# Compact 32x32 blocks for the triangular inverse of a chunked recurrence, and both token tiles taken through its levels side by side

### What does this kernel compute?

```python
def step(S, inp):
    r_t, w_t, k_t, v_t, a_t, b_t = inp
    sa = jnp.einsum('bhvk,bhk->bhv', S, a_t)
    S = S * w_t[:, :, None, :] + sa[..., None] * b_t[:, :, None, :] + v_t[..., None] * k_t[:, :, None, :]
    y = jnp.einsum('bhvk,bhk->bhv', S, r_t)
    return S, y
```

### What does the change do?

Levels 1 to 4 keep only the 32x32 diagonal blocks. Ti, the new TTc and Y1 have 32 columns for each of the 16 heads instead of 64, and a matmul phase has 64 matmuls of 32x32 by 32 columns (four per head, one for each diagonal quarter of the array) instead of 32 matmuls of 64x64 by 64 columns. Level 5, which joins two 32x32 blocks, has 32 such matmuls; ACT spreads TTc into TTi (`expand_act`) and DVE adds the off-diagonal block. The pairs of level 0 are set with two predicated copies from PSUM instead of a product and a sum; MT is copied without its mask, that of tile 1 by ACT. The level phases of the two tiles alternate; the two gate phases of tile 1, `asq` and `bon` stand later in their engines' order, and the PSUM banks of the recurrence are dealt out anew. Some semaphores are merged and two small constants are added at the start.

```diff
-    Ti = [at(f"Ti{tt}", [P, 16, CH], F32, (100, 0)[tt]) for tt in range(TT)]
-    Y1 = [at(f"Y1{tt}", [P, 16, CH], F32, (104, 4)[tt]) for tt in range(TT)]
+    Ti = [at(f"Ti{tt}", [P, 16, LB], F32, (100, 0)[tt]) for tt in range(TT)]
+    TTc = [at(f"TTc{tt}", [P, 16, LB], F32, (102, 2)[tt]) for tt in range(TT)]
+    Y1 = [at(f"Y1{tt}", [P, 16, LB], F32, (104, 4)[tt]) for tt in range(TT)]
...
-    blocks = lambda b: pair_of(b).rearrange("p (i c) -> p i c", c=CH)
+    blocks = lambda b: bank[b].rearrange("p (i c) -> p i c", c=LB)
+    over16c = lambda x: x.unsqueeze(1).broadcast_to([P, 16, LB])
+    quarter = lambda r: slice(LB * r, LB * r + LB)
...
-    LEVEL_BANK = (0, 4)
-    X_BANK = (0, 4)
-    S_BANK = (2, 3, 6)
-    Y_BANK = 0
+    LEVEL_BANK = (0, 2)
+    X_BANK = (4, 0)
+    S_BANK = (6, 7, 6)
+    Y_BANK = 4
...
-        for tt in range(TT):
-            pool.tensor_copy(TTi[:, tt], over16(c_id[:])).then_inc(sem("level_set"), 1)
+        pool.wait_ge(sem("norm_in"), 16)
+        pool.dma_start(lnx_g[:], A["rwkv_lnx_g"][0].partition_broadcast(P)).then_inc(sem("norm_in"), 16)
+        pool.dma_start(lnx_b[:], A["rwkv_lnx_b"][0].partition_broadcast(P)).then_inc(sem("norm_in"), 16)
         pool.wait_ge(sem("rw_b"), 1)
         pool.memset(Y1[1][:], 0.0).then_inc(sem("level_set"), 1)
+        pool.tensor_copy(TTc[1][:], over16c(c_idc[:])).then_inc(sem("level_set"), 1)
+        pool.wait_ge(sem("rkba"), 5)
+        pool.tensor_copy(TTc[0][:], over16c(c_idc[:])).then_inc(sem("level_set"), 1)
...
         if li == 1:
-            pe.wait_ge(sem("made0"), 2) if tt == 0 else pe.wait_ge(sem("made1"), 4)
-        for p, s_, h_ in lockstep():
-            last = pe.matmul(bank[b + s_][half(h_), p * CH:(p + 1) * CH], MT[tt][half(h_), 8 * s_ + p, :],
-                             Ti[tt][half(h_), 8 * s_ + p, :], start=True, stop=True)
+            pe.wait_ge(*((sem("made0"), 2) if tt == 0 else (sem("mt1"), 1)))
+        for i in range(16):
+            for r in range(4) if li < 5 else (0, 2):
+                m = MT[tt][quarter(r), i, quarter(1 if li == 5 else r % 2)]
+                last = pe.matmul(bank[b][quarter(r + 1 if li == 5 else r), i * LB:(i + 1) * LB], m,
+                                 Ti[tt][quarter(r), i, :], start=True, stop=True)
         last.then_inc(sem(f"y1_{tt}"), 1)
 
     def level_d_pe(pe, tt, li):
 
-        b = LEVEL_BANK[tt]
+        b = LEVEL_BANK[tt] + 1
         pe.wait_ge(sem(f"y1c{tt}"), li)
-        for p, s_, h_ in lockstep():
-            last = pe.matmul(bank[b + 2 + s_][half(h_), p * CH:(p + 1) * CH], Y1[tt][half(h_), 8 * s_ + p, :],
-                             TTi[half(h_), tt, 8 * s_ + p, :], start=True, stop=True)
+        for i in range(16):
+            for r in range(4) if li < 5 else (1, 3):
+                last = pe.matmul(bank[b][quarter(r - 1 if li == 5 else r), i * LB:(i + 1) * LB],
+                                 Y1[tt][quarter(r), i, :], TTc[tt][quarter(r), i, :], start=True, stop=True)
         last.then_inc(sem(f"dl{tt}"), 1)
...
-        pe.wait_ge(sem(f"made{tt}"), 3)
-        pe.wait_ge(sem(f"y1c{tt}"), 5)
-        pe.wait_ge(sem("mixed"), N_AB - R0)
+        if tt == 0:
+            pe.wait_ge(sem("made0"), 3)
+            pe.wait_ge(sem("made1"), 3)
+            pe.wait_ge(sem("mixed"), N_AB - R0)
+        else:
+            pe.wait_ge(sem("made1"), 2)
+            pe.wait_ge(sem("tt0"), 6)
...
-        pe.wait_ge(sem("rw_g"), 1)
-        gate_pe(pe, 0, 1, 4)
         level_y_pe(pe, 0, 1)
         pe.wait_ge(sem("x_out"), 16)
-        pe.wait_ge(sem("rw_g"), 2)
+        pe.wait_ge(sem("rw_g"), 1)
         product_pe(pe, 1, 0)
         level_d_pe(pe, 0, 1)
+        gate_pe(pe, 0, 1, 2)
+        level_y_pe(pe, 0, 2)
+        pe.wait_ge(sem("rw_g"), 2)
+        level_y_pe(pe, 1, 1)
+        level_d_pe(pe, 0, 2)
+        level_d_pe(pe, 1, 1)
+        pe.wait_ge(sem("mt1"), 1)
+        pe.wait_ge(sem("made1"), 1)
+        product_pe(pe, 0, 1)
+        level_y_pe(pe, 0, 3)
+        level_y_pe(pe, 1, 2)
+        level_d_pe(pe, 0, 3)
+        level_d_pe(pe, 1, 2)
+        pe.wait_ge(sem("made0"), 4)
+        product_pe(pe, 1, 1)
+        level_y_pe(pe, 0, 4)
+        level_y_pe(pe, 1, 3)
+        level_d_pe(pe, 0, 4)
+        level_d_pe(pe, 1, 3)
         decay_pe(pe, 0, 0)
         pe.wait_ge(sem("ex"), 7)
-        level_y_pe(pe, 0, 2)
-        pe.wait_ge(sem("made1"), 2)
-        product_pe(pe, 0, 1)
-        level_d_pe(pe, 0, 2)
-        gate_pe(pe, 1, 0, 0)
-        pe.wait_ge(sem("rw_g"), 3)
-        level_y_pe(pe, 0, 3)
-        pe.wait_ge(sem("made0"), 4)
-        product_pe(pe, 1, 1)
-        level_d_pe(pe, 0, 3)
-        gate_pe(pe, 1, 1, 0)
-        pe.wait_ge(sem("rw_g"), 4)
-        level_y_pe(pe, 0, 4)
-        level_d_pe(pe, 0, 4)
-        level_y_pe(pe, 1, 1)
+        level_y_pe(pe, 0, 5)
+        level_y_pe(pe, 1, 4)
+        level_d_pe(pe, 0, 5)
+        level_d_pe(pe, 1, 4)
         decay_pe(pe, 1, 0)
-        pe.wait_ge(sem("ex"), 8)
-        level_y_pe(pe, 0, 5)
-        level_d_pe(pe, 1, 1)
-        level_d_pe(pe, 0, 5)
-        level_y_pe(pe, 1, 2)
 
         x_first_pe(pe, 0)
+        level_y_pe(pe, 1, 5)
         s_first_pe(pe, 0)
         u_pe(pe, 0)
-        level_d_pe(pe, 1, 2)
+        level_d_pe(pe, 1, 5)
         s_last_pe(pe, 0)
-        level_y_pe(pe, 1, 3)
+        pe.wait_ge(sem("ex"), 8)
+        gate_pe(pe, 1, 0, 0)
         x_state_pe(pe, 1)
         s_state_pe(pe, 1)
-        level_d_pe(pe, 1, 3)
         u_pe(pe, 1)
-        level_y_pe(pe, 1, 4)
+        gate_pe(pe, 1, 1, 1)
         s_last_pe(pe, 1)
-        level_d_pe(pe, 1, 4)
         y_first_pe(pe, 0)
-        level_y_pe(pe, 1, 5)
         y_state_pe(pe, 1)
-        level_d_pe(pe, 1, 5)
-
+
+        pe.wait_ge(sem("rw_g"), 4)
...
         x_out_of(act, 1)
-        gate_out(act, 0, 1, 4)
+        level_matrix_act(act, 1)
+        gate_out(act, 0, 1, 2)
+        act.activation(asq[:], za[:, :, 0:AW], ACT.Square).then_inc(sem("a_sq"), 1)
+        expand_act(act, 0)
         decay_out(act, 0, 0, dec)
+        decay_out(act, 1, 0, dec)
+        x_out_act(act, 0)
+        expand_act(act, 1)
+        u_out_act(act, 0)
         gate_out(act, 1, 0, 0)
-        gate_out(act, 1, 1, 0)
-        decay_out(act, 1, 0, dec)
-        act.activation(asq[:], za[:, :, 0:AW], ACT.Square).then_inc(sem("a_sq"), 1)
-        x_out_act(act, 0)
-        u_out_act(act, 0)
         x_out_act(act, 1)
         u_out_act(act, 1)
+        gate_out(act, 1, 1, 1)
...
+    def level_matrix_act(act, tt):
+
+        act.wait_ge(sem(f"prod{tt}"), 1)
+        act.activation(MT[tt][:], product_half(tt, 0, 0), ACT.Copy).then_inc(sem("mt1"), 1)
+
+    def expand_act(act, tt):
+
+        act.wait_ge(sem(f"tt{tt}"), 5)
+        for e, col in ((0, 5), (1, 0)):
+            act.activation(TTi[:, tt, :, quarter(e)], TTc[tt][:], ACT.Copy,
+                           scale=first_half[:, col:col + 1]).then_inc(sem("spread"), 1)
...
-        product_dve(dve, 0, 0, 0)
-        product_dve(dve, 0, 0, 1)
         dve.wait_ge(sem("level_set"), 4)
         level_set_dve(dve, link, 0)
+        level_matrix_dve(dve, 0)
+        product_dve(dve, 0, 0, 1)
         mix_dve(dve, link, LAST)
         level_y_dve(dve, 0, 1)
-        product_dve(dve, 1, 0, 0)
         level_d_dve(dve, 0, 1)
+        level_set_dve(dve, link, 1)
         product_dve(dve, 1, 0, 1)
+        level_y_dve(dve, 0, 2)
+        level_y_dve(dve, 1, 1)
         mix_sum_dve(dve, LAST)
-        level_y_dve(dve, 0, 2)
-        level_set_dve(dve, link, 1)
         level_d_dve(dve, 0, 2)
+        level_d_dve(dve, 1, 1)
         product_dve(dve, 0, 1, 0)
+        level_y_dve(dve, 0, 3)
+        level_y_dve(dve, 1, 2)
         product_dve(dve, 0, 1, 1)
-        level_y_dve(dve, 0, 3)
         level_d_dve(dve, 0, 3)
+        level_d_dve(dve, 1, 2)
         product_dve(dve, 1, 1, 0)
         level_y_dve(dve, 0, 4)
+        level_y_dve(dve, 1, 3)
         product_dve(dve, 1, 1, 1)
         level_d_dve(dve, 0, 4)
-        level_y_dve(dve, 1, 1)
+        level_d_dve(dve, 1, 3)
         level_y_dve(dve, 0, 5)
-        level_d_dve(dve, 1, 1)
+        level_y_dve(dve, 1, 4)
+        level_d_dve(dve, 0, 5)
+        level_d_dve(dve, 1, 4)
+
+        x_out_dve(dve, 0)
+        level_y_dve(dve, 1, 5)
+        u_out_dve(dve, 0)
+        level_d_dve(dve, 1, 5)
+        st_dve(dve, 0)
         dve.wait_ge(sem("bonus"), 2)
         dve.tensor_reduce(bon[:], heads4(rkr[:]), AX.X, ALU.add).then_inc(sem("bon"), 1)
-        level_d_dve(dve, 0, 5)
-        level_y_dve(dve, 1, 2)
-
-        x_out_dve(dve, 0)
-        u_out_dve(dve, 0)
-        level_d_dve(dve, 1, 2)
-        st_dve(dve, 0)
-        level_y_dve(dve, 1, 3)
         x_out_dve(dve, 1)
-        level_d_dve(dve, 1, 3)
         u_out_dve(dve, 1)
         subln_sum_dve(dve, link)
-        level_y_dve(dve, 1, 4)
         st_dve(dve, 1)
-        level_d_dve(dve, 1, 4)
         subln_rms_dve(dve, link)
-        level_y_dve(dve, 1, 5)
```

(96 more changed lines are left out.)

### What does the profiler show before the change?

The page is one execution under the profiler, slowest core; times in us unless marked ns, Lnnn a source line. Parts: engine busy times, 40 slices in busy tenths (PEclk is TensorE's granted clock), DMA queues, the critical chain, the costliest instruction groups (busy, mean ns, idle before and its releaser), DMA issues.

```text
span 2501.7 us, 34091 instructions
## 1 busy us (share of the span) xinstructions
PE 2468.9 (99%) x14237; PEld 2079.1 (83%) x14237; DVE 1539.6 (62%) x1984; ACT 1196.9 (48%) x1593; POOL 151.2 (6%) x173
## 2 busy tenths in 40 slices
PE   9999999999999999999999999999999999999998
PEld 7888778888888888888888978888888888888886
DVE  5556775766556556456566778666546546556565
ACT  6445432565345345344455555555435445344453
POOL 4000324100000000000100000000000000000000
PEclk9999999999999999999999999999999999999999
DMA  8556512655555555555554654445555555565554
GB/s 277 185 183 210 178 32 70 219 195 185 197 185 186 199 187 185 194 192 195 185 197 145 209 168 152 157 167 190 195 187 186 194 193 185 189 195 187 194 192 144
DMA packets 225150, 454.41 MB, mean 182 GB/s; under 512 B 7897, under 2 KB 16407, under 8 KB 223723
## 3 DMA queue, kind: packets, MB, share of 16 engines
q1 hardware_dynamic: 219165, 430.63, 52.6%
q0 software_dynamic: 3936, 18.59, 2.2%
q10 hardware_dynamic: 1902, 3.07, 0.4%
HBM read 446.57 MB, written 2.10 MB: 179 GB/s over the span
## 4 chain that ended last, share of the span: by engine, by line
PE 94%; DVE 3%; ACT 1%; DMA 1%; issue 0%; SPq 0%; DVEq 0%; ACTq 0%
PE psum L326 19%; PE psum L328 19%; PE psum L327 19%; PE psum L904 17%; PE psum L905 9%; PE psum L908 1%; DVE wlo L305 1%; PE psum L1924 1%; PE psum L1915 1%; PE psum L485 1%; PE psum L1241 1%; PE psum L1242 1%; PE psum L1243 1%; PE psum L907 1%; DMA raw<-in_c_w_out 1%; PE psum L2599 0%
## 5 line engine op out<-in xcount | busy, mean ns | idle before, releaser
L305 DVE TENSOR_TENSOR wlo<-raw,whi 128x2048 fp32r<-128x2048 f32 (+1 forms) x243 | 564.4, 2334 | 399.5 <-ACT whi L294 399.4
L294 ACT ACTIVATE whi<-raw 128x2048 fp32r<-128x2048 f32 (+1 forms) x243 | 462.1, 1913 | 417.3 <-DMA raw<-in_w_mlp_down 327.4
L904 PE MATMUL psum<-uTT,whi 128*128 128x512 f32 x1800 | 636.9, 398 | 0.0
L309 DVE SCALAR_TENSOR_TENSOR wlo<-raw,gpre,whi 128x512 fp32r<-128x512 f32 (+1 forms) x656 | 439.9, 736 | 230.5 <-ACT whi L297 230.3
L297 ACT ACTIVATE whi<-raw,gpre 128x512 fp32r<-128x512 f32 (+1 forms) x656 | 412.5, 706 | 210.5 <-DMA raw<-in_w_mlp_up 186.8
L905 PE MATMUL psum<-uTT,wlo 128*128 128x256 f32 x1800 | 505.6, 281 | 0.0
L326 PE MATMUL psum<-whi,uTT 128*128 128x512 f32 (+2 forms) x1216 | 474.9, 391 | 5.2 <-DVE wlo L305 2.5
L328 PE MATMUL psum<-whi,uTT 128*128 128x512 f32 (+2 forms) x1216 | 467.4, 384 | 0.0
L327 PE MATMUL psum<-wlo,uTT 128*128 128x512 f32 (+2 forms) x1216 | 466.9, 384 | 0.0
L904 PEld LDWEIGHTS psum<-uTT,whi 128*128 128x128 f32 x1800 | 338.2, 188 | 82.5
L328 PE MATMUL psum<-whi,hTl 128*128 128x512 f32 x1024 | 398.5, 389 | 0.0
(11 more groups left out here) (398 smaller groups left out, 1765.7 us busy)
## 6 DMA issues: line engine op xcount, KB each, us to landing
raw<-in_w_mlp_up SPq DMA_DIRECT2D x128, 1024.0 KB, 5.3
raw<-in_w_mlp_down SPq DMA_DIRECT2D x128, 1024.0 KB, 5.1
raw<-in_ab_w_in SPq DMA_DIRECT2D x48, 1024.0 KB, 5.2
raw<-in_w_ple_gate SPq DMA_DIRECT2D x32, 1024.0 KB, 5.1
raw<-in_c_w_in SPq DMA_DIRECT2D x24, 1024.0 KB, 5.3
raw<-in_ab_w_out SPq DMA_DIRECT2D x16, 1024.0 KB, 5.5
raw<-in_c_w_out SPq DMA_DIRECT2D x16, 1024.0 KB, 5.1
raw<-in_c_w_in SPq DMA_DIRECT2D x12, 736.0 KB, 4.4
```

The costliest lines, as they stand in the source:

```text
L294: act.activation(whi[:, q, :, 0:n], raw[:, q, :, 0:n], ACT.Copy).then_inc(hi_ready, 1)
L305: dve.tensor_tensor(wlo[:, q, :, 0:n], raw[:, q, :, 0:n], whi[:, q, :, 0:n].bitcast(F32), ALU.subtract).then_inc(lo_ready, 1)
L309: last = dve.scalar_tensor_tensor(out=wlo[:, q, k, 0:n], in0=raw[:, q, k, 0:n], scalar=gpre[:, gain, 4 * q + k:4 * q + k + 1], in1=whi[:, ...
L904: pe.matmul(o, whi[:, q, k, c], both_T(kk), start=(kk == 0), stop=False)
```

### How fast was the old version?

| | before |
|---|---|
| median of 3 runs | 2505.36 us (2504.53 to 2505.55) |
| profiled execution, its own time | 2503.43 us |
| its span in the profile | 2501.7 us |
| PE busy | 2468.9 us (99%) |
| DVE busy | 1539.6 us (62%) |
| ACT busy | 1196.9 us (48%) |
| POOL busy | 151.2 us (6%) |
| 340 to 442 us: PE, DVE, ACT, POOL busy | 94.0, 65.6, 22.0, 35.4 us |

### Faster or slower?

The edit cost 1.1% of the run time.

| | before | after |
|---|---|---|
| median, all runs beside each other | 2505.45 us (2504.53 to 2505.72) | 2531.09 us (2530.27 to 2532.12) |
| ratio after to before | | 1.0107, 95% interval 1.0094 to 1.0119 |
| profiled execution, its own span | 2501.7 us | 2529.7 us |
| first phase of level 1 begins | 345.3 us | 343.6 us |
| first state phase (`x_first`, chunk 0) begins | 388.4 us | 413.4 us |

A forecast was written before the change was run, and what follows sets the result against it. PE was taken to bound the levels, shedding 22 us, with DVE 10 us less; the output projection's weight load, behind POOL's gated work, would let 14.5 us, up to 18, reach the end: 2489 us, range 2481 to 2500.

The forecast's parts named there:

- PE would shed 22 us: Level phases on PE: twenty phases take 40 us; with 0.95 us a phase, 20 x 1.1 = 22 us less.
- strongest way to lose: Level phases: 30 ns a record whatever its size, 28 us more, less 10 from DVE: 2523 us; slower by over 0.2% 0.06.
- The 10 us that this sum took off again for DVE: Levels 1 to 4 on DVE: halved operands save 8 x (0.6 + 0.35 + 0.3) = 10 us.
- the forecast gain: `u` of chunk 0 about 378 us instead of 393; the end moves only with the output projection's load, 14.5 us, up to 18.
- DVE's work shrank as forecast: DVE in levels 1 to 4: operands halve, 10 us less.
- The state steps without levels among them: Recurrence after the levels: the second tile's states start about 28 us earlier, since no level stands between the state steps.

### Why was the prediction wrong?

**What was predicted and what came.** 2489 us, 16 us faster, was forecast; it became 2531 us, 25.6 us slower.

**The main cause: PE cannot be given instructions as fast as the new level phases use them up.** The change makes each level matmul half as wide both ways and doubles their number: 1024 more matmul records and 1024 more weight loads. In long runs of short matmuls PE gets 128 such pairs every 3.73 us, 29.1 ns a pair. From the first level phase to the first state phase the changed kernel issues 2404 pairs (sixteen phases of 128, two of 64, three products of 64, a gate of 4, two decays of 16); 2404 x 29.1 ns = 70.0 us, and the trace has 343.6 to 413.4 us, 69.7 us. The kernel before has 1064 pairs in its 43.1 us there, 40 ns each: it was bound by PE's work and not by the supply. The test: with half the instructions in levels 1 to 4 for the same columns (half of the inverses left out) the stretch took 41.1 us and the kernel 2502.7 us, 28.4 less, more than the whole loss.

That the supply is that of instructions is read from three things: the pauses fall inside phases, where no semaphore stands; they are 256 instructions apart, with 32 or 64 columns a matmul and at a granted clock of 1.00 or 0.50; and the DMA queue marked "instruction" moves packets of 16.4 KB, one per about 257 instructions. What takes 3.73 us in the refill no run here shows; the packets themselves took about 1.2 us each, an estimate from their share of the DMA engines' time. The Trainium skill (Runtime: NRT & Kernel Launch, Instruction fetch mechanics) says that an engine's instruction memory is refilled in blocks of 256 instructions, and with this the trace agrees. It also says that the cost of a block's end is mostly hidden; here it is not, with up to 2.7 us of idle PE per block.

**The step that failed.** The prediction priced a record of a 32x32 tile at about 7 ns, 0.95 us a phase, because a phase over four quadrants took 15 ns a record. The array does come near this: the first level phase after the change took 1.28 us for 128 records, 10 ns each. But a phase of 64 records is shorter than one step of the supply, so a rate read from it is the array's and not one that lasts. Sustained, a record costs 29.1 ns, and a phase of 128 records 3.7 us instead of 0.95. "PE would shed 22 us" was therefore wrong in its sign: the stretch grew by 26.6 us.

**The other side was named with the right size.** The prediction's strongest way to lose was a record that costs 30 ns whatever its size, 28 us more in the phases, for 2523 us. This is what the levels do, 29.1 ns; "slower" had a chance of 0.06 all the same. The reason behind it differs, since bursts ran at 10 ns: it is no floor of the array, so that the size came out right partly by luck. The 10 us that this sum took off again for DVE were worth nothing.

**Even with half the instructions the forecast gain was not there.** It had `u` of chunk 0 end near 378 us, 15 us earlier than the 393 of before. With half the instructions in levels 1 to 4 it ended at 392.0 us: the stretch ahead of the first state phase took 41.1 us against 43.1 before, so even that leaner form wins only 2 us there. Two things held it. Up to 370.4 us PE still paused, 6.3 us in all, and took 27.6 ns a pair. Behind that it did not pause, but worked at a granted clock of 0.64: its second decay phase took 3.57 us where the first took 1.95. No run separates the two.

**The late tail, a second and smaller cause.** The prediction saw that `bon`, the sum that POOL's gated operations wait for, would come late behind the state of chunk 0 and make these operations the gate of the next weights. It missed two things. The root for the attention half now ran beside POOL's gated operations, and five of its thirteen DVE instructions of 0.17 us took 1.8 to 2.3 us, each until a POOL instruction ended; the root came at 446.2 us, and a copy behind it held PE for 4.9 us. With roots and `bon` moved to where POOL is idle they took 0.17 us again and the kernel 2524.3 us, 6.8 less; up to 2.2 us of this may have another source, since the first state phase already began that much earlier. The Trainium skill (SBUF — State Buffer, Who interferes with whom) has a pair of ports shared by DVE and POOL: DVE wants it for copies and scalar operations that run in a two-port mode, and in part for operations with two inputs in SBUF, and one engine can block the other for a whole instruction. The traces agree, with ends of both engines 0.02 to 0.03 us apart. The other thing was the last gate, late behind `u` of chunk 1. With it moved ahead of the state steps as well POOL ended its gated operations sooner by 8.5 us (430.3 us for 438.9), and the time stayed, 2523.4: the gates now held PE's state phases back by 6.3 us, and these ended as late.

**What held.** DVE's work shrank as forecast (711 for 1245 ns, 482 for 749, 422 for 689) and no gain from it shows, since DVE waits for PE. The state steps without levels among them are shorter: from the first state phase to the second tile's first (`x_first` of tile 1) 22 us (413.4 to 435.7) against 30 (388.4 to 418.5).

**The clock.** It fell, in the end to 0.5, after PE began to pause, and products and decays took about twice as long. Yet it cost little: in the changed kernel itself a step of 128 pairs took 3.73 us at a granted clock of 1.00 (from 370.5 us) and again at 0.50 (from 378.0 us). Only from 396.9 to 413.4 us did PE fall behind the supply, 520 pairs in 16.5 us where 29.1 ns a pair make 15.1, so about 1.4 us, an estimate from these two rates. With eight large matmuls added as filler the clock stood at 0.89 and 0.98 in two windows of 10 us; the first state phase began at the same 413.4 us and the kernel took 2531.0 us. That run alone would prove little, as the filler itself took about 14 us of PE.

### What carries over to other kernels?

Count PE's instructions as a resource of its own: before matmuls are cut into smaller ones, multiply the weight loads and matmuls of the whole stretch (two of each for an fp32 matmul) by the 14.6 ns per instruction that held here, and compare with the stretch as it is. A rate read from a short phase need not last in a long one. Pauses marked "issue" in the middle of a phase, at equal distances in instructions, are the sign. Where work is moved for one engine's sake, look at what the other engines will then run beside it, above all small DVE instructions beside POOL.

### What did the runs show of the hardware that was not expected?

- In long runs of short matmuls PE received 256 instructions in mostly 3.73 us (single steps took 3.3 to 4.0), 14.6 ns each, at a granted clock of 1.00 or 0.50 and with 32 or 64 columns a matmul.
- Matmuls of 32x32 by 32 columns in four quarters took 10 ns a record at full clock while instructions lasted; 32x32 by 64 columns 17 ns (1.09 us for 64).
- DVE instructions on 16 columns took 0.17 us with POOL idle; beside POOL's tensor operations five of thirteen took 1.8 to 2.3 us, and the chain 12.6 us instead of 2.6.
